# Order of evacuation, convolution taps and SiLU in the FFN loop of a hybrid decoder layer

## The chip, the cores and the metric

The kernel runs on the 8 cores of one Trainium2 chip. The batch of 4 sequences of 4096 tokens is split so that each core writes 2048 tokens; the cores don't talk to each other. The time is the device time of the slowest core in microseconds (us), for one launch.

A core has five engines with a queue of instructions each: TensorE (PE in the profile), VectorE (DVE), ScalarE (ACT), GpSimd (POOL) and SyncE (SP, which issues the transfers here).

## The reference

One decoder layer: a mixer (an SSD branch and an RWKV-7 branch side by side), then a convolutional gated FFN. The change lies in the FFN:

```
hn = _rms_norm(h, pre_ffn_norm[l])
u = _causal_dwconv(hn @ ffn_w_up[l], ffn_conv_w[l], ffn_conv_b[l])
gate, val = jnp.split(u, 2, axis=-1)
f = (jax.nn.silu(gate) * val) @ ffn_w_down[l]
h = h + _rms_norm(f, post_ffn_norm[l])
```

The model width is 1024, the FFN width 2816 for each of gate and value, and the depthwise causal convolution has 3 taps over time with a bias.

## The kernel before

The program has two parts. The first, some 3,850 us, is the mixer over 32 chunks of 128 tokens; it writes `h` to a scratch tensor `hscr`. The change doesn't touch it. After a barrier the FFN weights are loaded and cast to bf16, and the FFN runs over 8 blocks (`tb`) of 256 tokens.

Channels lie on partitions and tokens along the free dimension. The 22 groups of 128 channels are taken in pairs, `fp` from 0 to 10, `j` being the member of the pair and `gv` gate or value. The helpers for one pair are:

- `A_pe(fp)`, called A(fp) below: the up-projection, 32 matmuls of 256 columns into two PSUM banks, `pub[0]` and `pub[1]` (one for each `j`). There is no second pair of banks, so it can't start before the previous pair's banks were copied out.
- `A_rest(fp)`: two ScalarE copies of the banks into `U[q]` (the evacuation; `q` is `fp % 2`); two small VectorE copies which put the last two tokens of the block before in front of `U` and save the last two of this one in `carry`; four ScalarE activations which write `cacc` = the third tap times `U` plus the bias.
- `B_nonpe(fp)`: eight VectorE scalar_tensor_tensor instructions (stt), four for each of the other two taps, added into `cacc`; then SiLU of the gate on ScalarE into `sgt`; then the product with the value on VectorE, into `actT` in bf16.
- `B_pe(fp)`, called B(fp) below: the down-projection, 8 matmuls of 512 columns, which have `actT` as the stationary operand and add to the four banks `pf` over all pairs of a block.

`U`, `cacc`, `sgt` and `actT` have two buffers each. The first pair of a block is prepared by A(0) and `A_rest(0)`; the loop then issues A(fp+1), `B_nonpe(fp)`, B(fp), `A_rest(fp+1)`.

Every engine takes its instructions in the order in which the program issues them to it. A scheduler class, `Sched`, puts a semaphore wait ahead of an instruction for each buffer it reads or writes that was last written or read elsewhere. It tracks whole buffers, so that all of `U[q]` is one thing: the ScalarE taps wait for the carry copy into it. Waits between instructions of TensorE are left out; those between instructions of ScalarE or of VectorE are made.

After the pairs 3 and 7 a generator (`prep_sub`) prepares half of the next block's input: a load of `h`, Square with sum on ScalarE, a small VectorE and a GpSimd instruction, a scaled copy on ScalarE (`hbB`), 8 transposes on TensorE into `pT`, and a VectorE copy into `hnB`. The last block has none. At the end of a block the four banks `pf` are copied to `fo` by ScalarE, normalised, added to `h` and stored.

All instructions go through helpers, and so the profile shows the helpers' lines: L353 matmul, L356 transpose, L344 activation, L334 scalar_tensor_tensor, L325 tensor_tensor, L350 VectorE copy, L362 transfers. Tiles tell them apart.

Of the kernel before, what the change touches and what calls it, by code (L numbers as in the profile page):

```python
# [9 lines left out]
ALU = mybir.AluOpType  # L10
# [250 lines left out]
def build_nc():  # L261
# [10 lines left out]
    try:  # L272
      with ExitStack() as st:
# [30 lines left out]
        def sb(name, shape, dt, stack=st):  # L304
            return TB(stack.enter_context(nc.sbuf_tensor("sb_" + name, shape, dt)), name)
# [11 lines left out]
        def _xrw(r, w):  # L317
            r = rd(*r)
            w = rd(*w)
            rr = [x for x in r if id(x) not in PSB]  # L320
            ww = list(w) + [x for x in r if id(x) in PSB and x not in w]
            return rr, ww
# [4 lines left out]
        def ts(eng, o, a, s1, s2, op0, op1, r, w):  # L327
            if s2 is None:
                S.op(eng, lambda e: e.tensor_scalar(out=o, in0=a, scalar1=s1, scalar2=None, op0=op0), *_xrw(r, w))
            else:  # L330
                S.op(eng, lambda e: e.tensor_scalar(out=o, in0=a, scalar1=s1, scalar2=s2, op0=op0, op1=op1), *_xrw(r, w))  # L331

        def stt(eng, o, a, s, b, op0, op1, r, w):
            S.op(eng, lambda e: e.scalar_tensor_tensor(out=o, in0=a, scalar=s, in1=b, op0=op0, op1=op1), *_xrw(r, w))  # L334

        def act(o, a, func, r, w, bias=None, scale=None, accum=None):
            kw = {}
            if bias is not None:
                kw["bias"] = bias
            if scale is not None:  # L340
                kw["scale"] = scale
            if accum is not None:
                kw["accum_out"] = accum
            S.op("act", lambda e: e.activation(out=o, in_=a, func=func, **kw), *_xrw(r, w))  # L344

        def cp(eng, o, a, r, w):
            if eng == "act":
                act(o, a, AF.Copy, r, w)
            else:
                S.op(eng, lambda e: e.tensor_copy(out=o, in_=a), *_xrw(r, w))  # L350

        def mm(o, l, rh, start, stop, r, w):
            S.op("pe", lambda e: e.matmul(out=o, lhsT=l, rhs=rh, start=start, stop=stop, skip_group_check=True), *_xrw(r, w))  # L353
# [10 lines left out]
        def v3(ap, a):  # L364
            return ap.rearrange("p (a b) -> p a b", a=a)

        par = sb("par", [128, NPAR], F32)
# [20 lines left out]
        def P(name, c):  # L388
            return par[:, PC[name] + c:PC[name] + c + 1]
# [14 lines left out]
        with ExitStack() as stA:  # L404
# [12 lines left out]
            with ExitStack() as stS:  # L417
# [8 lines left out]
                for k in range(8):  # L426
                    load_rows(D["win"][:, k * 3336:(k + 1) * 3336], 3336,
                              lambda stg, k=k: (ts("dve", Win[:, k, :], stg[:, 0:3336], P("g1", k), None,
                                                   ALU.mult, None, (stg, par), (Win,)) if k % 2 == 0 else
                                                act(Win[:, k, :], stg[:, 0:3336], AF.Copy, (stg, par), (Win,), scale=P("g1", k))))  # L430
                ts("pool", Win[:, :, 2816:3328], Win[:, :, 2816:3328], 0.5, None, ALU.mult, None, (Win,), (Win,))
                for k in range(8):
                    load_rows(D["wout"][:, k * 1024:(k + 1) * 1024], 1024,
                              lambda stg, k=k: cp("act", Wout[:, k, :], stg[:, 0:1024], (stg,), (Wout,)))
# [526 lines left out]
        TBK = 256  # L961
        NTB = NT_MAIN * TT // TBK
        with ExitStack() as stB:
# [6 lines left out]
            with ExitStack() as stS:  # L970
# [17 lines left out]
                for k in range(8):  # L988
                    for hf in range(2):
                        load_rows2(D["wup"][:, k * 5632 + hf * 2816:k * 5632 + (hf + 1) * 2816], 2816,  # L990
                                   lambda stg, n, k=k, hf=hf: cast_up(stg, n, k, hf))
# [10 lines left out]
            U = [sb("U%d" % q, [128, 2, 2, 2 + TBK], F32, stB) for q in range(2)]  # L1002
            cacc = [[sb("cacc%d_%d" % (q, gv), [128, 2, TBK], F32, stB) for gv in range(2)] for q in range(2)]
# [33 lines left out]
            def prep_gen(tb):  # L1037
                for sub in range(2):
                    prep_sub(TT + tb * TBK + sub * TT, tb % 2, sub, hnB[tb % 2], 2 + sub * TT)
                    yield  # L1040
# [3 lines left out]
            for tb in range(NTB):  # L1044
                q2 = tb % 2
                pgen = prep_gen(tb + 1) if tb + 1 < NTB else None
                pf = [[pool_banks[0], pool_banks[1]], [pool_banks[2], pool_banks[3]]]
                pub = [pool_banks[4], pool_banks[5]]

                def A_pe(fp):  # L1050
                    for j in range(2):
                        f = 2 * fp + j
                        for gv in range(2):
                            col = gv * 2816 + f * 128
                            for k in range(8):
                                mm(pub[j][:, gv * TBK:(gv + 1) * TBK], Wup[:, k, col:col + 128], hnB[q2][:, k, 2:2 + TBK], k == 0, k == 7,
                                   (WupB[k][gv], hnB[q2]), (pub[j],))

                def A_rest(fp):
                    q = fp % 2  # L1060
                    Uq = U[q]
                    for j in range(2):
                        cp("act", Uq[:, j, :, 2:2 + TBK], v3(pub[j][:], 2), (pub[j],), (Uq,))
                    f0 = 2 * fp
                    cp("dve", Uq[:, :, :, 0:2], carry[:, f0:f0 + 2, :, :], (carryB[fp],), (Uq,))
                    cp("dve", carry[:, f0:f0 + 2, :, :], Uq[:, :, :, TBK:TBK + 2], (Uq,), (carryB[fp],))
                    ca = cacc[q]
                    for j in range(2):
                        for gv in range(2):
                            ch = gv * 22 + f0 + j  # L1070
                            act(ca[gv][:, j, :], Uq[:, j, gv, 2:2 + TBK], AF.Identity, (Uq, par), (ca[gv],), bias=P("fcb", ch),
                                scale=P("fcw", ch * 3 + 2))

                def B_nonpe(fp):
                    q = fp % 2
                    Uq = U[q]
                    ca = cacc[q]
                    f0 = 2 * fp
                    for k in range(2):
                        for j in range(2):  # L1080
                            for gv in range(2):
                                ch = gv * 22 + f0 + j
                                stt("dve", ca[gv][:, j, :], Uq[:, j, gv, k:k + TBK], P("fcw", ch * 3 + k), ca[gv][:, j, :], ALU.mult, ALU.add,
                                    (Uq, par, ca[gv]), (ca[gv],))
                    act(sgt[q][:], ca[0][:], AF.Silu, (ca[0],), (sgt[q],))
                    tt("dve", actT[q][:], sgt[q][:], ca[1][:], ALU.mult, (sgt[q], ca[1]), (actT[q],))

                def B_pe(fp):
                    q = fp % 2
                    a3 = actT[q]  # L1090
                    for j in range(2):
                        f = 2 * fp + j
                        for sub in range(2):
                            for hf in range(2):
                                mm(pf[sub][hf][:], a3[:, j, sub * TT:(sub + 1) * TT], Wdown[:, f, hf * 512:(hf + 1) * 512], f == 0, f == 21,
                                   (a3, WdB[f // 3]), (pf[sub][hf],))

                A_pe(0)
                A_rest(0)
                for fp in range(11):  # L1100
                    if fp + 1 < 11:
                        A_pe(fp + 1)
                    B_nonpe(fp)
                    B_pe(fp)
                    if fp + 1 < 11:
                        A_rest(fp + 1)
                    if pgen is not None and fp in (3, 7):
                        next(pgen, None)
                for sub in range(2):
                    for hf in range(2):  # L1110
                        cp("act", fo[sub][:, hf * 512:(hf + 1) * 512], pf[sub][hf][:], (pf[sub][hf],), (fo[sub],))
                if pgen is not None:
                    for _ in pgen:
                        pass
                for sub in range(2):
                    fq = fo[sub]
                    o4 = 4 * sub
                    act(junkF[:], fq[:], AF.Square, (fq,), (junkF, fsm), accum=fs[:, o4:o4 + 1])
                    ts("dve", fs[:, o4 + 2:o4 + 3], fs[:, o4:o4 + 1], 1.0 / 1024, 1e-6, ALU.mult, ALU.add, (fsm,), (fsm,))
                    rsqrt_small(fs[:, o4 + 3:o4 + 4], fs[:, o4 + 2:o4 + 3], 1, (fsm,), (fsm,))  # L1120
                    stt("dve", fq[:], fq[:], fs[:, o4 + 3:o4 + 4], pfn[:], ALU.mult, ALU.mult, (fq, fsm, pfn), (fq,))
                    tt("dve", fq[:], fq[:], hld[q2][:, sub, :], ALU.add, (fq, hld[q2]), (fq,))
                    r0 = tb * TBK + sub * TT
                    last.append(dma("sp", out[r0:r0 + TT, :], fq[:], "ost%d" % sub, (fq,), (outB,)))
# [31 lines left out]
```

How the kernel before makes its waits and increments, by code:

```python
    def _emit_waits(self, eng, acc):  # L61
        for semkey, val in acc.items():
            h = self._sem_handle(semkey)
            self.prog[eng].append(lambda e, h=h, val=val: e.wait_ge(h, val))
            k = self.known[eng]
            if k.get(semkey, 0) < val:
                k[semkey] = val
            if semkey in self.sems:
                sn = self.snap.get((semkey, val))
                if sn:
                    for kk, vv in sn.items():
                        if k.get(kk, 0) < vv:
                            k[kk] = vv
# [20 lines left out]
    def op(self, eng, fn, reads=(), writes=()):  # L94
        self._deps(eng, reads, writes)
        self.cnt[eng] += 1
        n = self.cnt[eng]
        h = self.sems[eng]
        self.prog[eng].append(lambda e, fn=fn, h=h: fn(e).then_inc(h, 1))
        tok = (eng, n, eng)
        sn = dict(self.known[eng])
        sn[eng] = n
        self.snap[(eng, n)] = sn
        self._mark(tok, reads, writes)
        return tok
# [1 line left out]
    def dma(self, queue, fn, semkey, reads=(), writes=()):  # L107
        if semkey not in self.dma_sems:
            self.dma_sems[semkey] = self.stack.enter_context(self.nc.semaphore("d_" + semkey))
            self.dma_cnt[semkey] = 0
        self._deps(queue, reads, writes)
        self.dma_cnt[semkey] += 16
        val = self.dma_cnt[semkey]
        h = self.dma_sems[semkey]
        self.prog[queue].append(lambda e, fn=fn, h=h: fn(e).then_inc(h, 16))
        tok = (semkey, val, "dma")
        self._mark(tok, reads, writes)
        return tok
```

## Time and profile before

| what | value |
|---|---|
| median of 3 runs | 4747.69 us (4746.97 to 4750.13) |
| the profiled execution | 4747.84 us |
| its span on the slowest core (core 3) | 4746.3 us |
| spans of all 8 cores | 4728.2 to 4746.3 us |
| busy share: PE, DVE, ACT, POOL | 50%, 53%, 34%, 2% |
| mean granted TensorE clock, core 3 | 0.659 |
| one FFN block (from B(0) to the next B(0)) | 102.30 us |

The span is the time between the first and the last instruction of a core in the profiled execution. Busy time counts an engine's instructions without their waits. Idle time is put down to the semaphore that ended it. The granted clock is 1.00 at 2.4 GHz and 0.50 at 1.2 GHz. The duration of a group of matmuls goes to the end of the last one and overlaps the start of the next group a little; the distance between starts is the better measure of a rate.

### The profile page before, as it was taken

What the parts mean: (1) busy time and instruction counts of PE and PEld (TensorE: products, weight loads), DVE (VectorE), ACT (ScalarE), POOL (GpSimd) and SP (SyncE); (2) the same over time, 40 slices, a digit from 0 to 9 for tenths busy, and PEclk for the clock granted to TensorE, in tenths of its full rate; (3) what the DMA queues carried; (4) which work ended last, traced back from release to release, by engine and by line L of the source; (5) the groups of instructions that cost most, each with busy time, mean ns of one, the idle gap of its engine ahead of it and who ended that gap; (6) DMA issues with size and microseconds to landing.
All of it is one profiled execution on the core that took longest, in us unless ns stands there. A gap on an engine that the chain in (4) does not pass through costs nothing.

```text
span 4746.3 us, 57945 instructions; the slowest of 8 cores (4728.2 to 4746.3 us)
## 1 busy us (share of the span) xinstructions
PE 2381.2 (50%) x19759; PEld 1811.1 (38%) x19759; DVE 2494.4 (53%) x4892; ACT 1593.7 (34%) x2828; POOL 108.2 (2%) x164
## 2 busy tenths in 40 slices
PE   1455555555555444544444444444444316776776
PEld 1444444444444333333323333333333214444444
DVE  1556556556555555554455555445555414555555
ACT  2333333333333322322232232223223234444454
POOL 1000000000000000000000000000000000000000
PEclk9565666666665656666666566665666558888888
DMA  5000000000000000000000000000000180000000
GB/s 180 10 5 5 10 5 5 5 10 5 5 14 1 14 14 1 14 14 14 14 14 14 1 14 14 14 14 14 14 1 14 37 282 14 32 19 23 19 19 18
DMA packets 21458, 110.99 MB, mean 23 GB/s; under 512 B 2608, under 2 KB 2736, under 8 KB 17072
## 3 DMA queue, kind: packets, MB, share of 16 engines
q1 hardware_dynamic: 21168, 107.29, 6.6%
q8 instruction: 162, 2.65, 0.2%
q14 instruction: 128, 1.05, 0.1%
HBM read 89.98 MB, written 17.30 MB: 23 GB/s over the span
## 4 chain that ended last, share of the span: by engine, by line
DVE 30%; PE 29%; ACT 18%; issue 14%; DMA 5%; POOL 2%; DVEq 1%; ACTq 0%; SPq 0%; POOLq 0%
PE ps_pb L353 26%; DVE sb_B L325 4%; DVE sb_AC L334 4%; ACT sb_B L344 3%; ACT L344 2%; DVE sb_cacc L334 2%; ACT sb_cacc L344 2%; DVE sb_PPm L350 2%; ACT sb_AC L344 2%; DVE sb_AKs L325 2%; ACT sb_xb L344 2%; DMA sb_xt<-x_in 1%; DVE sb_AC L331 1%; DVE sb_B L334 1%; PE ps_pTR L356 1%
## 5 line engine op out<-in xcount | busy, mean ns | idle before, releaser
L353 PE MATMUL ps_pb<-sb_xT,sb_Win 128*128 128x131 bf16 x5632 | 513.7, 268 | 1.3 <-POOL sb_xT L350 1.3
L353 PEld LDWEIGHTS ps_pb<-sb_xT,sb_Win 128*128 128x128 bf16 x5632 | 482.1, 124 | 50.4 <-issue 45.3
L353 PE MATMUL ps_pb<-sb_hnB,sb_Wup 128*128 128x256 bf16 (+1 forms) x3168 | 381.6, 280 | 21.7 <-ACT sb_U L344 18.4
L334 DVE SCALAR_TENSOR_TENSOR sb_cacc<-sb_U,sb_par,sb_cacc 128x256 f32<-128x256 f32 x704 | 293.2, 480 | 112.3 <-ACT sb_cacc L344 111.2
L353 PEld LDWEIGHTS ps_pb<-sb_hnB,sb_Wup 128*128 128x128 bf16 x3168 | 308.6, 106 | 103.4 <-issue 36.1
L344 ACT ACTIVATE sb_UT<-sb_UTfT 128x512 bf16<-128x512 f32 x224 | 141.1, 630 | 525.4 <-PE ps_pb L353 377.3
L353 PE MATMUL ps_pb<-sb_UT,sb_PPm 128*128 128x64 bf16 x1536 | 168.1, 225 | 292.8 <-DVE sb_PPm L350 229.7
L334 DVE SCALAR_TENSOR_TENSOR sb_AC<-sb_raw,sb_par,sb_AC 128x128 f32<-128x128 f32 x768 | 269.9, 351 | 82.9 <-DVE sb_AC L334 1.6
L353 PE MATMUL ps_pb<-sb_PPm 128*128 128x128 bf16 x2560 | 301.9, 302 | 9.3 <-ACT sb_sm L344 9.3
L353 PE MATMUL ps_pb<-sb_Wdown,sb_actT 128*128 128x512 bf16 x704 | 205.2, 444 | 155.4 <-DVE sb_actT L325 154.7
L353 PEld LDWEIGHTS ps_pb<-sb_PPm 128*128 128x128 bf16 x2560 | 261.5, 143 | 32.9 <-issue 32.9
L350 DVE CAST sb_PPm<-ps_pb 128x512 bf16<-128x512 f32 x384 | 260.8, 686 | 18.4 <-PE ps_pb L353 18.4
L325 DVE TENSOR_TENSOR sb_UTfT<-sb_UTfT,ps_pb 128x512 f32<-128x512 f32 x224 | 153.8, 687 | 177.2 <-PE ps_pb L353 177.2
L353 PEld LDWEIGHTS ps_pb<-sb_UT,sb_PPm 128*128 128x128 bf16 x1536 | 107.8, 109 | 363.7 <-issue 362.7
L344 ACT ACTIVATE sb_PPm<-ps_pb 128x512 bf16<-128x512 f32 x384 | 215.2, 586 | 59.3 <-PE ps_pb L353 59.3
L356 PE MATMUL ps_pT<-sb_identb,sb_xb 128*128 128x128 bf16 x256 | 32.4, 306 | 385.6 <-ACT sb_xb L344 385.6
L344 ACT ACT_TABLE_LOAD x129 | 165.5, 1283 | 145.2 <-PE ps_pb L353 118.6
L344 ACT ACTIVATE sb_cacc<-sb_U,sb_par 128x256 f32<-128x256 f32 x352 | 182.5, 589 | 48.5 <-DVE sb_U L350 48.5
L353 PE MATMUL ps_pb<-sb_GA,sb_X 128*128 128x256 bf16 x512 | 126.4, 327 | 129.5 <-DVE sb_ABs L325 129.5
L344 ACT ACTIVATE sb_raw<-ps_pb 128x393 f32<-128x393 f32 x128 | 63.4, 495 | 371.2 <-PE ps_pb L353 371.2
L356 PEld LDWEIGHTS ps_pT<-sb_identb,sb_xb 128*128 128x128 bf16 x256 | 24.8, 138 | 396.2 <-issue 396.2
L353 PEld LDWEIGHTS ps_pb<-sb_Wdown,sb_actT 128*128 128x128 bf16 x704 | 70.4, 107 | 262.0 <-issue 215.5
(187 smaller groups left out, 4480.4 us busy)
## 6 DMA issues: line engine op xcount, KB each, us to landing
sb_stageB<-wup SPq DMA_DIRECT2D x16, 1408.0 KB, 10.5
sb_xt<-x_in SPq DMA_DIRECT2D x32, 512.0 KB, 3.9
sb_stageA<-win SPq DMA_DIRECT2D x8, 1668.0 KB, 9.7
sb_stageB<-wdown SPq DMA_DIRECT2D x7, 1536.0 KB, 10.6
sb_ht<-x_in SPq DMA_DIRECT2D x17, 512.0 KB, 4.3
hscr<-sb_ht SPq DMA_DIRECT2D x17, 512.0 KB, 2.9
sb_hld<-hscr SPq DMA_DIRECT2D x17, 512.0 KB, 3.9
out<-sb_fo SPq DMA_DIRECT2D x16, 512.0 KB, 2.7
```

The lines of the kernel that those rows point to most:

```text
L325: S.op(eng, lambda e: e.tensor_tensor(out=o, in0=a, in1=b, op=op), *_xrw(r, w))
L331: S.op(eng, lambda e: e.tensor_scalar(out=o, in0=a, scalar1=s1, scalar2=s2, op0=op0, op1=op1), *_xrw(r, w))
L334: S.op(eng, lambda e: e.scalar_tensor_tensor(out=o, in0=a, scalar=s, in1=b, op0=op0, op1=op1), *_xrw(r, w))
L344: S.op("act", lambda e: e.activation(out=o, in_=a, func=func, **kw), *_xrw(r, w))
L350: S.op(eng, lambda e: e.tensor_copy(out=o, in_=a), *_xrw(r, w))
L353: S.op("pe", lambda e: e.matmul(out=o, lhsT=l, rhs=rh, start=start, stop=stop, skip_group_check=True), *_xrw(r, w))
L356: S.op("pe", lambda e: e.transpose(out=o, in_=a, identity=ident), *_xrw(r, w))
```

## The change

The helpers `A_rest` and `B_nonpe` are cut into parts, and the parts are issued in another order. The instructions and their operands stay the same.

```diff
-                def A_rest(fp):
-                    q = fp % 2
-                    Uq = U[q]
+                def A_evac(fp):
+                    Uq = U[fp % 2]
                     for j in range(2):
                         cp("act", Uq[:, j, :, 2:2 + TBK], v3(pub[j][:], 2), (pub[j],), (Uq,))
+
+                def A_carry(fp):
+                    Uq = U[fp % 2]
                     f0 = 2 * fp
                     cp("dve", Uq[:, :, :, 0:2], carry[:, f0:f0 + 2, :, :], (carryB[fp],), (Uq,))
                     cp("dve", carry[:, f0:f0 + 2, :, :], Uq[:, :, :, TBK:TBK + 2], (Uq,), (carryB[fp],))
+
+                def A_taps(fp):
...
                     for j in range(2):
                         for gv in range(2):
                             ch = gv * 22 + f0 + j
                             act(ca[gv][:, j, :], Uq[:, j, gv, 2:2 + TBK], AF.Identity, (Uq, par), (ca[gv],), bias=P("fcb", ch),
                                 scale=P("fcw", ch * 3 + 2))
 
-                def B_nonpe(fp):
+                def B_stt(fp, k):
...
-                    for k in range(2):
-                        for j in range(2):
-                            for gv in range(2):
...
+                    for j in range(2):
+                        for gv in range(2):
+                            ch = gv * 22 + f0 + j
+                            stt("dve", ca[gv][:, j, :], Uq[:, j, gv, k:k + TBK], P("fcw", ch * 3 + k), ca[gv][:, j, :], ALU.mult, ALU.add,
+                                (Uq, par, ca[gv]), (ca[gv],))
+
+                def B_silu_mult(fp):
+                    q = fp % 2
+                    ca = cacc[q]
                     act(sgt[q][:], ca[0][:], AF.Silu, (ca[0],), (sgt[q],))
                     tt("dve", actT[q][:], sgt[q][:], ca[1][:], ALU.mult, (sgt[q], ca[1]), (actT[q],))
...
                 A_pe(0)
-                A_rest(0)
+                A_evac(0)
+                A_carry(0)
+                A_taps(0)
                 for fp in range(11):
-                    if fp + 1 < 11:
+                    nxt = fp + 1 < 11
+                    if nxt:
                         A_pe(fp + 1)
-                    B_nonpe(fp)
+                        A_evac(fp + 1)
+                    B_stt(fp, 0)
+                    if nxt:
+                        A_carry(fp + 1)
+                        A_taps(fp + 1)
+                    B_stt(fp, 1)
+                    B_silu_mult(fp)
                     B_pe(fp)
-                    if fp + 1 < 11:
-                        A_rest(fp + 1)
                     if pgen is not None and fp in (3, 7):
                         next(pgen, None)
```

## Rows read from the trace of the kernel before

**Rows 1.** The page: busy time by engine, over the whole span.

```profile
PE 2381.2 (50%) x19759; PEld 1811.1 (38%) x19759; DVE 2494.4 (53%) x4892; ACT 1593.7 (34%) x2828; POOL 108.2 (2%) x164
```

**Rows 2.** Busy time by stretch: start:end, length, busy us, granted clock, DMA.

```profile
4146.18:4248.48 102.30, 72.09 (x457) 47.42 (x457) 54.77 (x131) 50.60 (x92) 2.16 (x4) 0.87 0.06 21
4190.22:4195.46 5.24, 3.70 (x33) 3.04 (x32) 4.04 (x9) 2.43 (x5) 0.00 (x0) 1.00 0.00 0
4228.69:4232.06 3.37, 3.37 (x9) 1.14 (x10) 0.00 (x0) 0.83 (x2) 0.00 (x0) 0.50 0.00 0
```

**Rows 3.** Waits in the FFN, 3900 to 4746: us in total, times, longest.

```profile
ACT sb_sgt L344 <- DVE sb_cacc L334: 259.8, 87, 4.8
...
PE ps_pb L353 <- DVE sb_actT L325: 154.7, 67, 5.2
DVE sb_cacc L334 <- ACT sb_cacc L344: 111.2, 74, 1.9
```

**Rows 4.** Timeline, all engines, one step: start, us, instruction, count, idle before.

```profile
4211.69 2.60 PE L353 MATMUL ps_pb<-sb_hnB,sb_Wup 128*128 128x256 bf16 x17
...
4214.39 0.60 ACT L344 ACTIVATE sb_U<-ps_pb 128x512 f32<-128x512 f32 x1 [0.50 <-PE ps_pb L353]
4215.09 0.17 DVE L350 COPY sb_U<-sb_carry 128x8 f32<-128x8 f32 x1 [0.82 <-ACT sb_U L344]
4215.35 2.08 ACT L344 ACTIVATE sb_cacc<-sb_U,sb_par 128x256 f32<-128x256 f32 x4 [0.37 <-DVE sb_U L350]
...
4217.04 3.35 DVE L334 SCALAR_TENSOR_TENSOR sb_cacc<-sb_U,sb_par,sb_cacc 128x256 f32<-128x256 f32 x8 [1.51 <-ACT sb_cacc L344]
4220.09 0.63 ACT L344 ACTIVATE sb_sgt<-sb_cacc 128x512 f32<-128x512 f32 x1 [2.66 <-DVE sb_cacc L334]
4220.62 1.32 ACT L344 ACTIVATE sb_U<-ps_pb 128x512 f32<-128x512 f32 x2
4220.89 0.69 DVE L325 TENSOR_TENSOR sb_actT<-sb_sgt,sb_cacc 128x512 bf16<-128x512 f32 x1 [0.50 <-ACT sb_sgt L344]
...
4221.73 1.89 PE L353 MATMUL ps_pb<-sb_Wdown,sb_actT 128*128 128x512 bf16 x8 [1.90 <-DVE sb_actT L325]
```

**Rows 5.** Timeline of PE, 4128 to 4262: B(0), steady steps, B(10) and after.

```profile
4146.18 3.57 PE L353 MATMUL ps_pb<-sb_Wdown,sb_actT 128*128 128x512 bf16 x8 [4.24 <-DVE sb_actT L325]
...
4188.50 1.89 PE L353 MATMUL ps_pb<-sb_Wdown,sb_actT 128*128 128x512 bf16 x8 [1.54 <-DVE sb_actT L325]
4190.22 3.69 PE L353 MATMUL ps_pb<-sb_hnB,sb_Wup 128*128 128x256 bf16 x32
4195.46 1.89 PE L353 MATMUL ps_pb<-sb_Wdown,sb_actT 128*128 128x512 bf16 x8 [1.54 <-DVE sb_actT L325]
...
4228.69 3.57 PE L353 MATMUL ps_pb<-sb_Wdown,sb_actT 128*128 128x512 bf16 x8 [5.08 <-DVE sb_actT L325]
4232.06 4.31 PE L353 MATMUL ps_pb<-sb_hnB,sb_Wup 128*128 128x256 bf16 x32
...
4248.48 3.57 PE L353 MATMUL ps_pb<-sb_Wdown,sb_actT 128*128 128x512 bf16 x8 [4.25 <-DVE sb_actT L325]
4251.84 4.64 PE L353 MATMUL ps_pb<-sb_hnB,sb_Wup 128*128 128x256 bf16 x32
```

**Rows 6.** Timeline around the input preparation of pairs 3 and 7 (last row).

```profile
4169.74 2.07 ACT L344 ACTIVATE sb_cacc<-sb_U,sb_par 128x256 f32<-128x256 f32 x4 [0.37 <-DVE sb_U L350]
...
4171.73 1.04 ACT L344 ACTIVATE sb_hbB<-sb_hld 128x1024 bf16<-128x1024 f32 x1
...
4175.24 0.99 PE L356 MATMUL ps_pT<-sb_identb,sb_hbB 128*128 128x128 bf16 x8 [4.82 <-ACT sb_hbB L344]
...
4209.22 0.69 DVE L350 COPY sb_hnB<-ps_pT 128x1024 bf16<-128x1024 bf16 x1 [2.83 <-PE ps_pb L353]
```

**Rows 7.** Timeline of PE in the last block: B(0) and B(10).

```profile
4658.54 3.57 PE L353 MATMUL ps_pb<-sb_Wdown,sb_actT 128*128 128x512 bf16 x8 [4.60 <-DVE sb_actT L325]
...
4730.00 3.57 PE L353 MATMUL ps_pb<-sb_Wdown,sb_actT 128*128 128x512 bf16 x8 [5.08 <-DVE sb_actT L325]
```

More of the change, by code:

```diff
@@ L1066, in A_rest @@
                     cp("dve", carry[:, f0:f0 + 2, :, :], Uq[:, :, :, TBK:TBK + 2], (Uq,), (carryB[fp],))
+                def A_taps(fp):
+                    q = fp % 2
+                    Uq = U[q]
                     ca = cacc[q]
+                    f0 = 2 * fp
                     for j in range(2):
@@ L1078, in B_nonpe @@
                     f0 = 2 * fp
-                    for k in range(2):
-                        for j in range(2):
-                            for gv in range(2):
-                                ch = gv * 22 + f0 + j
-                                stt("dve", ca[gv][:, j, :], Uq[:, j, gv, k:k + TBK], P("fcw", ch * 3 + k), ca[gv][:, j, :], ALU.mult, ALU.add,
-                                    (Uq, par, ca[gv]), (ca[gv],))
+                    for j in range(2):
[4 more added lines that the diff above has]
+                def B_silu_mult(fp):
+                    q = fp % 2
+                    ca = cacc[q]
                     act(sgt[q][:], ca[0][:], AF.Silu, (ca[0],), (sgt[q],))
```

## The prediction

> **What bounds the kernel now.** I read the page first. Over the whole span no engine is above 53% [rows 1]. So no engine is full, and a move of work between queues pays or costs by the waits that it makes. The diff touches only the FFN loop, so I read that loop alone.
>
> The stretches come next [rows 2]. One block of 256 tokens, from the first down-projection of a block to that of the next, is 102.30 us, of which TensorE is busy 72.09, VectorE 54.77 and ScalarE 50.60. Again nobody is full. TensorE's mean granted clock there is 0.87; in the middle of a block it is 1.00 (2.4 GHz), and after the long pause at the block's end it is 0.50 (1.2 GHz).
>
> The waits of the loop [rows 3] show a ring of two engines: ScalarE's silu waits 259.8 us for the taps on VectorE, VectorE's taps wait 111.2 us for ScalarE's tap, and TensorE waits 154.7 us for `actT`. TensorE is served by the ring; it isn't in it.
>
> The timeline of one step shows the ring's pieces [rows 4]. A step is one pair of FFN blocks, `fp`. Up-projection ends at 4211.69 + 2.60 = 4214.29; the evacuation of its second half starts at 4214.39, the carry copy at 4215.09, the four ScalarE taps at 4215.35, the eight VectorE taps at 4217.04, silu at 4220.09, the product at 4220.89, the down-projection at 4221.73. Silu and the next evacuations share ScalarE: 4220.09, then 4220.62. The ring is stt, silu, evacuate next, carry, tap, stt. On TensorE it gives a step of 4195.46 - 4188.50 = 6.96 us, of which TensorE works 5.24 us at the full clock and idles for 1.54 in the record [rows 5].
>
> **What the change does, part by part.** No instruction is added or dropped. Per step the order on TensorE stays: up-projection A(fp+1), then down-projection B(fp). Two queues change. ScalarE had silu(fp), evacuate(fp+1), taps(fp+1); now it has evacuate(fp+1), taps(fp+1), silu(fp). VectorE had 8 taps(fp), product(fp), carry(fp+1); now it has 4 taps(fp), carry(fp+1), 4 taps(fp), product(fp). SP and POOL are passed by nothing: the normalisation of the next block and its load still come after fp 3 and 7.
>
> The point is what is now queued behind a wait for TensorE. Evacuate(fp+1) must wait for A(fp+1), carry(fp+1) must wait for the evacuation, taps(fp+1) for the carry copy. Before, silu(fp) and the product stood ahead of all of these, so that B(fp) never needed A(fp+1)'s results. Now silu(fp) stands behind taps(fp+1) on ScalarE, and the second half of taps(fp) behind carry(fp+1) on VectorE. B(fp) needs both. And A(fp+2) stands behind B(fp) on TensorE. So a loop closes through all three engines: A(fp+1), evacuate, carry, taps, silu(fp), product(fp), B(fp), A(fp+2). Nothing in it overlaps anything else in it.
>
> Its length from rows. From the end of A(fp+1): evacuation of the second half +0.10, carry copy +0.70, first tap +0.26, four taps until ScalarE takes the next instruction 1.99 (4169.74 to 4171.73 [rows 6]; the record says 2.07), so silu(fp) starts at +3.05. VectorE is ready earlier: its second four taps start near +1.25, and eight taps let silu start after 3.05, four of them about 3.35 x 4/8 = 1.6 sooner, so +2.7; ScalarE decides, with 0.35 us to spare. Then silu to product 0.80, product to B 0.84 [rows 4]: B(fp) starts at **4.69 us** after A(fp+1) ended. TensorE has nothing in those 4.69 us. Then B to A is 1.72 and A 3.69 at the full clock [rows 5]: 4.69 + 1.72 + 3.69 = **10.10 us** for a step, against 6.96.
>
> The first four taps of VectorE, the ScalarE evacuation of the first half, and the WAR waits cost nothing: they lie under B and A. Cover gone, the four taps would add 1.6 us; they need B + A under 1.6, which isn't near.
>
> The clock adds to it. Pauses like 4.69 stand in the trace: after 5.08 us B(10) ran at half speed (3.57 for 8) and the A behind it took 4.31; after 4.24 and 4.25 us, 3.57 again, then 4.64 [rows 5]. Granted clock of such a B: 0.50 [rows 2]. With B to A at 3.37 and A at 4.31 to 4.64 the step is 12.37 to 12.70. If the clock rose just as B ends, A would take its 3.69: 4.69 + 3.37 + 3.69 = 11.75. I take **12.4**, by the row with the pause nearest in kind (5.08, same B before it), and 11.8 to 12.7 as bounds; below them stands the full clock throughout (10.10), above them half the clock throughout: 4.69 + 3.37 + (2 x 3.37 + 0.2) = 15.0.
>
> The Trainium skill (TensorE: Matmul & The Clock Gate, section HAM oscillation) warns that matmul groups parted by waits pay the slow clock again in every round, which speaks against this change; by it the steps are 12.4, and without it 10.10. The trace's own pairs of pause and slow B say the same.
>
> Steps with normalisation (fp 3 and 7). Before, the transposes came 3.51 us after the Square on ScalarE (4171.73 to 4175.24 [rows 6]), and TensorE paused for it, 4.82 us. Now Square starts 0.53 after silu(3), the transposes would be ready 4.04 after silu; B(3) starts 1.64 after silu and, cold, lasts until 5.01. So that wait is hidden, and what stays is the eight transposes, 0.99: 1.0 us in place of a pause of 4.82. This is a gain of the new order, since TensorE is the one who is late.
>
> The block's end. B(9) starts 4.69 after A(10). Then no A is left; product(9) starts at +3.85, the eight taps(10) at +4.45, silu(10) +7.5, product +8.3, B(10) +9.15: B(9) to B(10) is 4.5 us instead of 6.96. From B(10) to the next block's B(0) it was 4248.48 - 4228.69 = 19.79: the output work, whose order is untouched. There silu(0) is now behind evacuate(1) and taps(1): counted from the first tap(0), 1.99 until the taps are issued, 1.42 for two evacuations, 0.26 to the first tap(1), 1.99 again, 5.66 in place of 4220.09 - 4215.35 = 4.74 [rows 4], so +0.9; while B(10) comes after a short pause of about 1.1 and may run at the full clock, up to 1.6 less. I set it to 0, with +-0.9.
>
> **The sum.** A block from B(0) to B(10) was 4228.69 - 4146.18 = 82.51; it becomes 9 x 12.4 + 2 x 1.0 + 4.5 = 118.1, so +35.6. Seven blocks: +249. The last has no normalisation: it was 4730.00 - 4658.54 = 71.46 [rows 7] and becomes 116.1, +44.6. Together +294. The profiled execution took 4747.84 us (span 4746.3; median 4747.69, lower by 0.15): 4747.8 + 294 = 5041.5, so **5042 us**, 6.2% slower.
>
> **Rivals.** *TensorE runs ahead (faster).* If A(fp+2) could start before B(fp), the ring would open and TensorE would set the pace at 5.24 us a step: blocks of 10 x 5.24 + 2.0 = 54.4 seven times and 52.4 once, 433 against 649 (7 x 82.51 + 71.46), so -216: **4532**. It decides once a step is under some 8.5 us, which wants the pause of 4.69 cut below about 3.2. For it: silu no longer delays the evacuations, so PSUM comes free earlier. Against it: the next block's A(0) had its banks free when the evacuations of 4220.62 ended at 4221.94, and its tokens since the copy at 4209.22, yet it started at 4232.06, behind B(10), after TensorE had idled 5.08 us for `actT` [rows 4 to 6]. TensorE keeps its order. Chance 3%. The Trainium skill (same page, section on the array's architectural detail) calls TensorE's queue a partial reorder window that pulls weight loads ahead of matmuls; read as if matmuls went too it would give this 4532, but in those rows none did.
>
> *The clock stays up.* Steps of 10.10: blocks 9 x 10.10 + 2 x 1.1 + 4.5 = 97.6 and 95.4, 779 against 649, +130: **4877**. For it: steady steps ran at 1.00 with pauses of 1.54. Against it: the slow B after 4.24 and after 5.08 us. 6%.
>
> *The clock never comes back.* Steps of 15.0: blocks 141.5 and 139.5, 1130 against 649, +481: **5229**. For it: TensorE works a smaller share of each step, 5.41 of 10.10, than the 72.09 of 102.30 of now. Against it: it then works 8 to 10 us in one piece, and in the rows A recovered within such a piece. 6%.
>
> *No net change*, some wait of the new ring not being there and the normalisation's gain making up for the rest: 2%. It would need steps of 8.5 us.
>
> **Chances.** The forecast has 83%. Its own range: steps of 11.8 and 12.7 move it by 72 steps x -0.6 and +0.3, -43 and +22; 0.2 us of error in the chain's pieces +-14; block ends +-7. So 4978 to 5085, which holds about 80% of all; I give 4975 to 5090. A measurement of this kernel tells 0.2% (9.5 us) from nothing: faster 3%, same 2%, slower 95%.
>
> **What would show it.** In the trace after: on TensorE, B idles about 4.7 us for `actT` in each step, 80 times, and A never waits for `U`; step 12 to 13 us in mid-block; B mostly 3.57; silu follows the taps on ScalarE with no idle time and no wait for `cacc`; carry copies wait for ScalarE for long, with VectorE idle; ScalarE idles for TensorE before the evacuations; span outside the FFN unchanged; mean clock of the FFN stretch below 0.87. Steps near 10.1 mean that I mis-sized the clock; A matmuls between a ready PSUM and B mean that TensorE's order was my error.

## The result and the profile after

The changed kernel takes 5026.53 us (median of 8 runs, 5025.05 to 5029.81), the kernel before 4749.07 us (8 runs, 4746.97 to 4750.51). The ratio is 1.0586, 95% interval 1.0574 to 1.0597: 5.9% slower, 277 us. The forecast was 5042 us, in a range of 4975 to 5090.

The profiled execution took 5027.71 us with a span of 5026.2 us on core 5; the rows of this section are of that core. First a block of 256 tokens and one step, as start:end, length, busy us of PE, PEld, DVE, ACT, POOL, granted clock, DMA share and GB/s:

```profile
4077.32:4213.88 136.56, 84.43 (x456) 50.46 (x457) 53.23 (x132) 50.56 (x91) 2.16 (x4) 0.77 0.04 16
4226.26:4239.25 12.99, 8.31 (x40) 4.89 (x41) 4.19 (x12) 3.80 (x7) 0.00 (x0) 0.76 0.01 1
```

Against [rows 2], a block grew from 102.30 to 136.56 us. VectorE and ScalarE do the same work in it, since nothing but order changed: they are busy 53.23 and 50.56 us (54.77 and 50.60 before), and one VectorE tap takes 0.48 us in both kernels. TensorE is busy for longer, 84.43 in place of 72.09, though it runs the same matmuls: the granted clock is 0.77 in place of 0.87.

The waits of the FFN stretch, 3900 to 5026, longest in total first (us in total, times, longest):

```profile
ACT sb_U L344 <- PE ps_pb L353: 548.8, 146, 7.7
DVE sb_U L350 <- ACT sb_U L344: 441.5, 73, 7.7
PE ps_pb L353 <- DVE sb_actT L325: 397.5, 88, 7.2
...
ACT sb_sgt L344 <- DVE sb_cacc L334: 29.8, 8, 3.7
```

In [rows 3] silu waited for VectorE 259.8 us in 87 waits; now it does so 8 times only, once a block, for the last pair, which has no successor. In its place stand three waits that follow each other: ScalarE for TensorE, VectorE for ScalarE, TensorE for VectorE. That is the new loop, read off a list. TensorE waits for `U` only 7 times, at the start of a block, as it did before.

One step, all engines, in order of time:

```profile
4229.62 4.95 PE L353 MATMUL ps_pb<-sb_hnB,sb_Wup 128*128 128x256 bf16 x32
...
4234.67 0.60 ACT L344 ACTIVATE sb_U<-ps_pb 128x512 f32<-128x512 f32 x1 [1.17 <-PE ps_pb L353]
4235.37 0.17 DVE L350 COPY sb_U<-sb_carry 128x8 f32<-128x8 f32 x1 [7.67 <-ACT sb_U L344]
4235.64 2.08 ACT L344 ACTIVATE sb_cacc<-sb_U,sb_par 128x256 f32<-128x256 f32 x4 [0.37 <-DVE sb_U L350]
...
4235.73 1.67 DVE L334 SCALAR_TENSOR_TENSOR sb_cacc<-sb_U,sb_par,sb_cacc 128x256 f32<-128x256 f32 x4
4237.63 0.62 ACT L344 ACTIVATE sb_sgt<-sb_cacc 128x512 f32<-128x512 f32 x1
4238.41 0.69 DVE L325 TENSOR_TENSOR sb_actT<-sb_sgt,sb_cacc 128x512 bf16<-128x512 f32 x1 [1.02 <-ACT sb_sgt L344]
...
4239.25 3.45 PE L353 MATMUL ps_pb<-sb_Wdown,sb_actT 128*128 128x512 bf16 x8 [4.68 <-DVE sb_actT L325]
4242.54 3.69 PE L353 MATMUL ps_pb<-sb_hnB,sb_Wup 128*128 128x256 bf16 x32
```

A ends at 4229.62 + 4.95 = 4234.57. Evacuation +0.10, carry +0.80, first tap +1.07, silu +3.06, product +3.84, B +4.68. In [rows 4] silu stood ahead of the next evacuation and waited for nothing but its own taps. Here it has no idle time ahead of it, so it took its turn as soon as the ScalarE taps of the next pair were issued; its last VectorE tap had ended at 4235.73 + 1.67 = 4237.40, before silu started at 4237.63.

TensorE alone: the first step of a block, its last two down-projections, the next block's B(0), and a step with the transposes:

```profile
4077.32 3.57 PE L353 MATMUL ps_pb<-sb_Wdown,sb_actT 128*128 128x512 bf16 x8 [6.81 <-DVE sb_actT L325]
4080.69 4.34 PE L353 MATMUL ps_pb<-sb_hnB,sb_Wup 128*128 128x256 bf16 x32
4089.71 3.57 PE L353 MATMUL ps_pb<-sb_Wdown,sb_actT 128*128 128x512 bf16 x8 [4.68 <-DVE sb_actT L325]
...
4188.78 3.57 PE L353 MATMUL ps_pb<-sb_Wdown,sb_actT 128*128 128x512 bf16 x8 [4.68 <-DVE sb_actT L325]
4193.15 3.57 PE L353 MATMUL ps_pb<-sb_Wdown,sb_actT 128*128 128x512 bf16 x8 [0.79 <-DVE sb_actT L325]
...
4213.88 3.57 PE L353 MATMUL ps_pb<-sb_Wdown,sb_actT 128*128 128x512 bf16 x8 [6.83 <-DVE sb_actT L325]
...
4250.92 3.57 PE L353 MATMUL ps_pb<-sb_Wdown,sb_actT 128*128 128x512 bf16 x8 [4.68 <-DVE sb_actT L325]
4254.28 1.06 PE L356 MATMUL ps_pT<-sb_identb,sb_hbB 128*128 128x128 bf16 x8
```

In mid-block the pause is 4.68 us in each step, where [rows 5] has 1.54. The transposes follow B without a wait of their own, where [rows 6] has 4.82.

One thing is needed to read the times of the experiments: in some of their executions one or two pairs of neighbouring cores had a lower granted clock and took some 10 to 80 us longer than the others, the time is that of the slowest core, and only the ratio of run 8 leaves such executions (two) out.

### The profile page after: what moved, and what is told of

It reads as the page before. It is cut to its first block, busy times and chain, and to the rows that moved or that the text cites. A ratio compares the mean times of both kernels' runs of the same rounds, so it can differ in the third digit from the quotient of the medians.

```text
span 5026.2 us, 57595 instructions; the slowest of 8 cores (5007.9 to 5026.2 us)
## 1 busy us (share of the span) xinstructions
PE 2473.6 (49%) x19759; PEld 1829.3 (36%) x19759; DVE 2482.7 (49%) x4892; ACT 1595.9 (32%) x2828; POOL 108.3 (2%) x164
## 4 chain that ended last, share of the span: by engine, by line
PE 35%; DVE 30%; ACT 16%; issue 12%; DMA 5%; POOL 2%; DVEq 1%; ACTq 0%; SPq 0%; POOLq 0%
PE ps_pb L353 32%; DVE sb_B L325 4%; DVE sb_AC L334 4%; ACT sb_B L344 3%; ACT L344 2%; DVE sb_cacc L334 2%; ACT sb_AC L344 2%; DVE sb_AKs L325 2%; DVE sb_PPm L350 2%; ACT sb_xb L344 1%; DMA sb_xt<-x_in 1%; DVE sb_AC L331 1%; DVE sb_B L334 1%; PE ps_pTR L356 1%; ACT sb_PPm L344 1%
## 5 line engine op out<-in xcount | busy, mean ns | idle before, releaser
L353 PE MATMUL ps_pb<-sb_Wdown,sb_actT 128*128 128x512 bf16 x704 | 308.5, 618 | 397.5 <-DVE sb_actT L325 397.5
L353 PEld LDWEIGHTS ps_pb<-sb_Wdown,sb_actT 128*128 128x128 bf16 x704 | 91.1, 138 | 570.8 <-issue 570.8
L344 ACT ACTIVATE sb_U<-ps_pb 128x512 f32<-128x512 f32 x176 | 105.0, 596 | 551.0 <-PE ps_pb L353 548.8
L350 DVE COPY sb_U<-sb_carry 128x8 f32<-128x8 f32 x88 | 15.2, 172 | 441.5 <-ACT sb_U L344 441.5
```

## The experiments

The edits of the runs 1, 5 and 7 are shown against the kernel before, written with the helpers of the changed kernel; the others are against the changed kernel. Each ratio is to the kernel before, measured beside the run.

**1. The evacuation alone ahead of silu.**

```diff
                     if nxt:
                         A_pe(fp + 1)
+                        A_evac(fp + 1)
                     B_stt(fp, 0)
                     B_stt(fp, 1)
                     B_silu_mult(fp)
                     B_pe(fp)
                     if nxt:
-                        A_evac(fp + 1)
                         A_carry(fp + 1)
                         A_taps(fp + 1)
```

> Only the evacuation of the next pair is issued ahead; silu and the product of this pair stand ahead of the carry copies and the ScalarE taps of the next. Theory (a loop through TensorE, whose length is what stands on ScalarE between the end of A(fp+1) and silu(fp)): silu waits for one evacuation, 0.10 + 0.53, product 0.80 later, B 0.84 later, so B idles about 2.3 us in a steady step (1.54 before, 4.68 in the changed kernel), the step is about 7.7 us at the full clock and up to 8.6 where the clock falls, 4800 to 4860 us in all. Rival (it is VectorE's order, carry copies in the middle of its taps, that costs): VectorE's order is that of the kernel before, so 4749.

Measured 4876.91 us (4 runs, 4871.82 to 4898.88), ratio 1.0281 (1.0254 to 1.0308). The step (core 3):

```profile
4236.65 0.60 ACT L344 ACTIVATE sb_U<-ps_pb 128x512 f32<-128x512 f32 x1 [1.17 <-PE ps_pb L353]
4237.14 0.62 ACT L344 ACTIVATE sb_sgt<-sb_cacc 128x512 f32<-128x512 f32 x1
...
4238.77 1.89 PE L353 MATMUL ps_pb<-sb_Wdown,sb_actT 128*128 128x512 bf16 x8 [2.22 <-DVE sb_U L350]
```

The pause is 2.22 us (2.3 expected). The row names the carry copy as what ended it; `actT`, which B reads, is written by the product just ahead of that copy on VectorE (4237.93). VectorE's order is that of the kernel before, and the kernel is 128 us slower all the same, so VectorE's order isn't the whole cause. The total missed its range by 17 us; the spans of six cores of the profiled execution, 4831.5 to 4842.0, are inside it, those of cores 2 and 3 (4868.8 and 4872.4) are not. The steps were 7.64 and 9.30 us in turn (4191.16, 4198.80, 4208.10), and 9.30 is above the 8.6 expected: after the same pause of 2.22 us B took 1.89 us in one step and 2.58 in the next, with 4.71 for the A behind it.

**2. VectorE's interleave taken back.**

```diff
                     B_stt(fp, 0)
+                    B_stt(fp, 1)
                     if nxt:
                         A_carry(fp + 1)
                         A_taps(fp + 1)
-                    B_stt(fp, 1)
                     B_silu_mult(fp)
```

> The changed kernel, but with all eight VectorE taps of this pair ahead of the carry copies of the next; ScalarE's order is that of the changed kernel. Theory (ScalarE's order alone closes the loop): VectorE's taps lie under TensorE's work in either order, B idles 4.68 us again, 5027 within 5 us. Rival (the interleave on VectorE costs): 4750 to 4860, as in the run with the evacuation alone.

Measured 5041.12 us (4 runs, 5028.15 to 5069.41), ratio 1.0621 (1.0585 to 1.0657). The median is outside the expected 5 us; the profiled execution, 5028.15, is inside, and its B waits 4.60 us in place of 4.68. The interval holds the changed kernel's 1.0586. So beside ScalarE's new order VectorE's half of the change neither costs nor helps: ScalarE's order alone makes the loop. Most of the 0.08 us is the product, which starts 0.72 after silu here (4237.21 to 4237.93) and 0.78 in the changed kernel.

**3. ScalarE's taps put back behind silu.**

```diff
                     if nxt:
                         A_carry(fp + 1)
-                        A_taps(fp + 1)
                     B_stt(fp, 1)
                     B_silu_mult(fp)
+                    if nxt:
+                        A_taps(fp + 1)
                     B_pe(fp)
```

> The changed kernel, but silu of this pair stands ahead of the four ScalarE taps of the next; the carry copies stay in the middle of VectorE's taps. Theory: the second path of the loop (evacuation, carry copy, last four VectorE taps, silu) is only 0.35 us shorter than the one through ScalarE's taps, so B idles about 4.35 us and the time falls by 80 x 0.33, to about 5000 (4985 to 5020). Rival (only ScalarE's taps ahead of silu cost): B idles about 2.3 us as with the evacuation alone, 4800 to 4860.

Measured 5011.80 us (4 runs, 5001.56 to 5042.85), ratio 1.0562 (1.0526 to 1.0598). The step:

```profile
4239.40 0.60 ACT L344 ACTIVATE sb_U<-ps_pb 128x512 f32<-128x512 f32 x1 [1.17 <-PE ps_pb L353]
4240.10 0.17 DVE L350 COPY sb_U<-sb_carry 128x8 f32<-128x8 f32 x1 [6.79 <-ACT sb_U L344]
...
4240.45 1.67 DVE L334 SCALAR_TENSOR_TENSOR sb_cacc<-sb_U,sb_par,sb_cacc 128x256 f32<-128x256 f32 x4
4241.81 0.63 ACT L344 ACTIVATE sb_sgt<-sb_cacc 128x512 f32<-128x512 f32 x1 [1.82 <-DVE sb_cacc L334]
...
4243.45 3.29 PE L353 MATMUL ps_pb<-sb_Wdown,sb_actT 128*128 128x512 bf16 x8 [4.15 <-DVE sb_actT L325]
```

Now silu waits for VectorE, 1.82 us, and the pause is 4.15. The second path is there, and it is 0.53 us shorter, not 0.35. Run 1 differs from this run in VectorE's order alone, and this run is 135 us slower: without ScalarE's half, VectorE's half does cost. Runs 2 and 3 together: each half of the interleave closes the long loop by itself, and to take back one of them leaves the other. Only without both (run 1) is the loop shorter, and it is gone only when the evacuation, too, is behind silu (the kernel before).

**4. TensorE two ahead, in the changed kernel.**

```diff
                 A_taps(0)
+                A_pe(1)
                 for fp in range(11):
                     nxt = fp + 1 < 11
                     if nxt:
-                        A_pe(fp + 1)
                         A_evac(fp + 1)
+                    if fp + 2 < 11:
+                        A_pe(fp + 2)
                     B_stt(fp, 0)
```

> The changed kernel's orders on ScalarE and VectorE, but on TensorE A(fp+2) is issued ahead of B(fp), so that A(fp+1) is finished a whole A and B before its results stand ahead of silu(fp). Theory (the loop is closed only by TensorE's order, A(fp+2) behind B(fp)): the loop opens; B never idles for long, the clock stays at 1.00 in mid-block, and the step is bounded by VectorE's own queue, carry copy 0.27, four taps with silu 1.98, product 0.80, 0.61, four taps 1.67, about 5.3 us; 10 x 5.3 + 3 for the transposes in place of 82.5 per block: 4540 (4510 to 4600). Rival (what costs is that ScalarE and VectorE disturb each other or wait for each other in this order, whatever TensorE does): above 4749.

Measured 4589.59 us (4 runs, 4570.70 to 4613.34), ratio 0.9665 (0.9621 to 0.9709): 3.4% faster than the kernel before, 437 us less than the changed kernel, by an edit which moves only TensorE's instructions. TensorE, core 3:

```profile
4187.34 1.89 PE L353 MATMUL ps_pb<-sb_Wdown,sb_actT 128*128 128x512 bf16 x8
4189.06 3.69 PE L353 MATMUL ps_pb<-sb_hnB,sb_Wup 128*128 128x256 bf16 x32
4192.59 1.89 PE L353 MATMUL ps_pb<-sb_Wdown,sb_actT 128*128 128x512 bf16 x8
...
4197.85 1.89 PE L353 MATMUL ps_pb<-sb_Wdown,sb_actT 128*128 128x512 bf16 x8
4200.19 0.61 PE L356 MATMUL ps_pT<-sb_identb,sb_hbB 128*128 128x128 bf16 x8 [0.45 <-ACT sb_hbB L344]
4200.67 3.69 PE L353 MATMUL ps_pb<-sb_hnB,sb_Wup 128*128 128x256 bf16 x32
4206.95 3.36 PE L353 MATMUL ps_pb<-sb_Wdown,sb_actT 128*128 128x512 bf16 x8 [2.59 <-DVE sb_actT L325]
```

A step is 4192.59 - 4187.34 = 5.25 us, without idle time: B doesn't wait, and neither does A. The same orders on ScalarE and VectorE which cost 277 us with one A ahead are now worth 160 us. The step with the transposes was sized too low: 4206.95 - 4197.85 = 9.10, which is 3.85 more than 5.25, where 1.5 was allowed. There are 14 such steps; 2.35 x 14 = 33 us is about the distance (31 us) from the expected 4540 to the lowest run, 4571.

**5. TensorE two ahead, in the kernel before.**

```diff
                 A_taps(0)
+                A_pe(1)
                 for fp in range(11):
-                    if nxt:
-                        A_pe(fp + 1)
                     B_stt(fp, 0)
                     B_stt(fp, 1)
                     B_silu_mult(fp)
-                    B_pe(fp)
                     if nxt:
                         A_evac(fp + 1)
                         A_carry(fp + 1)
                         A_taps(fp + 1)
+                    if fp + 2 < 11:
+                        A_pe(fp + 2)
+                    B_pe(fp)
```

> The kernel before's orders on ScalarE and VectorE, with A(fp+2) issued ahead of B(fp) on TensorE. Theory (before, TensorE served a ring of silu, evacuate, carry, tap, taps on ScalarE and VectorE and was not in it): the ring stays 6.96 us, B starts later by one A but nothing waits for it, so the same as before within 0.5% (4725 to 4775); the gain of two ahead comes only together with the changed order. Rival (TensorE's order alone is worth the gain of the previous run): about 4540.

Measured 4731.13 us (4 runs, 4730.36 to 4733.63), ratio 0.9960 (0.9945 to 0.9974), 19 us less than the kernel before. TensorE, core 1:

```profile
4194.03 3.69 PE L353 MATMUL ps_pb<-sb_hnB,sb_Wup 128*128 128x256 bf16 x32 [1.23 <-ACT sb_U L344]
4197.56 1.89 PE L353 MATMUL ps_pb<-sb_Wdown,sb_actT 128*128 128x512 bf16 x8
4201.00 3.69 PE L353 MATMUL ps_pb<-sb_hnB,sb_Wup 128*128 128x256 bf16 x32 [1.55 <-ACT sb_U L344]
```

The step stays 4201.00 - 4194.03 = 6.97 us; B has no wait and A waits 1.55 us for `U` instead. TensorE was outside the ring, and what it does earlier nobody needs earlier. So the 160 us of run 4 come from neither edit alone: the new order alone costs 277, two ahead alone saves 19, and the gain needs both.

**6. Matmuls without use in the pause.**

```diff
                         A_pe(fp + 1)
                         A_evac(fp + 1)
+                        for _ in range(14):
+                            mm(pTR[:].bitcast(F32), identb[:], Wdown[:, 0, 0:512], True, True, (identb, WdB[0]), (pTR,))
```

> The changed kernel with 14 more matmuls of 512 columns (3.0 us at the full clock) on TensorE behind each A(fp+1), whose result in a spare PSUM bank nobody reads. They add work to TensorE only in its idle 4.68 us. Theory (of the added time of a step, 12.24 - 6.96, 3.1 is the loop and 2.1 the clock): TensorE never rests for more than 1.7 us, the clock stays at 1.00 in mid-block, the step is 10.1 us, and the time is 5027 - 72 x 2.1 = about 4875 (4860 to 4900). Rival (the clock falls anyhow, or the slow matmuls have another reason): no faster than 5027, and slower if the added matmuls run at half speed, 6.0 us in place of 4.68, +1.3 a step, about 5130.

Measured 4888.35 us (4 runs, 4885.33 to 4918.93), ratio 1.0304 (1.0273 to 1.0335): 138 us less than the changed kernel, with more work. TensorE and the granted clock of the stretch:

```profile
4180.42 1.89 PE L353 MATMUL ps_pb<-sb_Wdown,sb_actT 128*128 128x512 bf16 x8 [1.65 <-DVE sb_actT L325]
4182.15 3.69 PE L353 MATMUL ps_pb<-sb_hnB,sb_Wup 128*128 128x256 bf16 x32
4185.89 2.97 PE L353 MATMUL ps_pTR<-sb_Wdown,sb_identb 128*128 128x512 bf16 x13
4190.50 1.89 PE L353 MATMUL ps_pb<-sb_Wdown,sb_actT 128*128 128x512 bf16 x8 [1.64 <-DVE sb_actT L325]
```

```profile
4180.42:4231.98 51.56, 42.55 (x274) 26.33 (x279) 21.81 (x58) 21.13 (x38) 0.54 (x1) 1.00 0.03 11
```

The rows show 13 of each 14 added matmuls, whose results nobody reads. The step is 4190.50 - 4180.42 = 10.08 us (10.10 was worked out for the full clock), and the clock is 1.00. So the changed kernel's mean step in a full block, 12.24 us (worked out below), is 10.08 for the loop and 2.16 for the clock. The time came out 13 us above the expected 4875, since the first step of each block is still slow (4167.72 to 4180.42, 12.70): its B follows the pause at the block's end, at half the clock. That leaves 64 steps in place of 72, and 64 x 2.16 = 138.

**7 and 8. A version built on run 4.** All 88 pairs form one sequence, so that the next block's first A, evacuation and taps are issued before the block ends, and output work and input preparation are laid between the pairs:

```diff
-            for tb in range(NTB):
+            for g in range(NG):
+                tb, fp = divmod(g, 11)
...
+                if g + 1 < NG:
+                    A_evac(g + 1)
+                if g + 2 < NG:
+                    A_pe(g + 2)
+                B_stt(g, 0)
+                if g + 1 < NG:
+                    A_carry(g + 1)
+                    A_taps(g + 1)
+                B_stt(g, 1)
+                B_silu(g)
+                for h in hooks.get((fp, 1), ()):
+                    h()
+                B_mult(g)
+                B_pe(g)
+                for h in hooks.get((fp, 2), ()):
+                    h()
```

The hooks are the pieces (Square, the small scalar operations, scaling, sum, load, scaled copy, transposes, copy out).

> A version built on the run with TensorE two ahead: the pairs of all blocks form one sequence, so that A, evacuation and taps of the next block's first pairs are issued before the end of this block; the output work (Square, scaling, sum) and the input preparation are spread over the following pairs in small pieces. Theory: a block is then 11 steps of 5.3 us plus what the extra work adds on the busiest queue, VectorE (2 x 1.29, 2 x 1.23 and 2 x 0.69 us, about 6), about 65 us in place of 102.3: 8 x -37, about 4450 (4420 to 4500). Rival (the output work at the block's end can't be hidden, since the down-projection's banks are needed at once): no better than the run with two ahead, about 4540.

Measured 4524.97 us (4 runs, 4509.00 to 4543.64), ratio 0.9538 (0.9504 to 0.9572). Better than run 4, and 25 us above the range. A block was 4221.94 - 4149.81 = 72.13 us and not 65. Waits from 4149 to 4222, such a block and the first wait of the next (us in total, times, longest):

```profile
PE ps_pb L353 <- ACT sb_U L344: 4.5, 2, 2.6
PE ps_pb L353 <- ACT sb_junkF L344: 4.2, 2, 2.1
PE ps_pb L353 <- DVE sb_actT L325: 3.9, 4, 1.3
ACT sb_junkF L344 <- DMA sb_hld<-hscr: 3.8, 1, 3.8
```

TensorE waits 12.6 us, of which 2.1 belong to the next block, and all of it is for ScalarE or for what ScalarE feeds. Square waited 3.8 us for its load, and the evacuations behind it in ScalarE's queue waited with it. Run 8 has the same loop, with a third input buffer and the pieces at other pairs:

> The version across blocks, with its remaining waits taken out: the load of the next block's input is issued in pair 0 into a third buffer (before, Square waited up to 4.4 us for it); at most one extra ScalarE instruction group of 1.3 us per pair, behind silu, where ScalarE has 5.3 - 4.0 = 1.3 us to spare; VectorE's extra pieces stand ahead of the product, where it waits 0.9 us for silu; the four copies of the down-projection's banks are shared by ScalarE and VectorE and stand just ahead of the product of the next pair 0. Theory (TensorE's 5.26 us a step is the bound, the 72.1 us of a block in the version before were waits of these kinds): 11 x 5.3 + 0.9 for the transposes + about 2 = 61 to 63 us a block, 8 x -10, so about 4430 (4415 to 4470). Rival (ScalarE and VectorE have too little left to take the extra work without delaying the steps, 54 and 55 us of work in a block of 62): at best 4500.

Measured 4437.36 us (5 runs, 4431.37 to 4507.06), ratio 0.9335 (0.9315 to 0.9356): 6.6% faster than the kernel before, inside the expected range and below the rival's 4500. Core 3, a stretch of a block and 1.20 us more, and the B(0) at either end of the block:

```profile
4185.23:4246.90 61.67, 60.45 (x462) 44.03 (x463) 53.69 (x137) 48.80 (x91) 2.48 (x4) 1.00 0.10 35
```

```profile
4185.23 1.89 PE L353 MATMUL ps_pb<-sb_Wdown,sb_actT 128*128 128x512 bf16 x8 [0.24 <-ACT sb_fo L344]
...
4245.70 1.89 PE L353 MATMUL ps_pb<-sb_Wdown,sb_actT 128*128 128x512 bf16 x8 [0.28 <-ACT sb_fo L344]
```

A block is 4245.70 - 4185.23 = 60.47 us. TensorE is busy for 98% of the stretch (60.45 of 61.67 us) at the full clock, so in this version TensorE is what bounds a block; in [rows 2] no engine was near that.

## Why the prediction was right

**The loop.** B was to start 4.69 us after A ended; it starts 4.68 after. Every piece stands where it was put: silu +3.05 and +3.06, product +3.85 and +3.84. That ScalarE decides and VectorE is ready 0.35 us before was right in kind; run 3, which opens that path, gives 0.53.

**TensorE keeps its order.** The rival of 4532 wanted A(fp+2) to pass B(fp). In the rows above every A stands behind its B. Issued in that order (run 4), it gives 4571 in its lowest run, so the rival's mechanism is real, and it was only the change that didn't contain it. One reading of mine was off: I gave TensorE 5.24 us of work in a step of 6.96, but in [rows 2] the stretch of 5.24 us runs from A to the next B and holds the pause (TensorE is busy 3.70 of it). The work of a step with a pause is the 1.72 + 3.69 = 5.41 that I used in the sum, so the forecast doesn't rest on the misreading. The rival does, and there 5.24 is near all the same: without a pause run 4 has 5.25 from B to B.

**The clock.** 12.4 us a step was taken between 11.8 and 12.7; measured 12.24 in a full block, (4188.78 - 4077.32 - 1.3 for the transposes) / 9. The mean was inside my bounds, but single steps weren't: in that block they go from 11.62 to 13.00, and in the last block one took 11.41. Where A took 4.96, the clock came back later than after any of the pauses in [rows 5]. In others it came back while B still ran (B of 3.20 to 3.46), which is earlier than my lowest case, where it came back as B ended (11.75). Long and short steps mix in a block, and their mean fell near 12.4 because they offset each other; nothing in the prediction foresaw that, so this part of the hit is luck. Run 6 shows that the clock is a term of its own, 2.16 us. Neither of the two rivals on it held in the changed kernel; the one of 4877 is near what run 6 measured with the clock kept up (4888).

**The sum, term by term.** From B(0) to B(10) a block took 115.83 us against the forecast 118.1: steps 9 x -0.16 = -1.4, the two groups of transposes 1.3 in place of 2.0, B(9) to B(10) 4.37 in place of 4.5. From B(10) to the next B(0) it took 20.73 against 19.79 before, +0.94; I had counted +0.9 and then set it to 0, because B(10) might have run at the full clock. It ran at half, after a pause of only 0.79. The last block took 113.0 against 116.1, which is +41.5 on the kernel before. Together 7 x (115.83 - 82.51) + 41.5 + 7 x 0.94 = 281, and the profiled spans differ by 5026.2 - 4746.3 = 280. The forecast was 294: 16 and 3 us too much in the blocks, 7 too little at their ends.

The Trainium skill (TensorE: Matmul & The Clock Gate, HAM oscillation) has the same picture, matmul groups parted by waits that start slow each time; the trace agrees, with a granted clock of 0.50 for the B after a pause of 4.68 us (4226.26 to 4229.62).

## What to carry to other kernels

An instruction issued earlier on its engine brings its wait along, and everything behind it in that queue then waits too (here the evacuation's wait for TensorE, with silu behind it). Before moving one, follow the ring: if what it waits for stands, on its own engine, behind something that waits for you, the overlap becomes a serial loop. The order of the engine that feeds the ring must move first (here TensorE two ahead), and then the same interleave pays: 160 us gained, where it cost 277.

## What the runs showed of the hardware

The granted clock has a third value here besides 1.00 and 0.50. In run 4 the profiled execution had cores 6 and 7 at spans of 4600.8 and 4611.6 us, the other six at 4555.6 to 4569.6. Core 7, TensorE, and its clock:

```profile
4235.17 2.27 PE L353 MATMUL ps_pb<-sb_Wdown,sb_actT 128*128 128x512 bf16 x8
4237.27 4.37 PE L353 MATMUL ps_pb<-sb_hnB,sb_Wup 128*128 128x256 bf16 x32
4241.47 2.28 PE L353 MATMUL ps_pb<-sb_Wdown,sb_actT 128*128 128x512 bf16 x8
```

```profile
4231.00:4243.50 12.50, 12.50 (x81) 8.67 (x80) 5.99 (x16) 8.76 (x16) 0.54 (x1) 0.81 0.00 1
```

The clock is 0.81, and a step is 4241.47 - 4235.17 = 6.30 us in place of 5.25. Lower mean clocks came in pairs of neighbouring cores (0 and 1, 2 and 3, 4 and 5, 6 and 7, in different executions). The Trainium skill (TensorE: Matmul & The Clock Gate, Part 1: The HAM clock gate) tells of a peak-current limit at 13/16 of the clock for a whole die. The value agrees, 13/16 = 0.81. The whole die doesn't: in this execution the cores 4 and 5 of the same die ran most of their A's in 3.69 us, as at the full clock, and in the profiled execution of run 8 the cores 0 and 1 had 0.81 from 4160 to 4190 while 2 and 3 had 1.00. What sets it off wasn't tried.

What this clock costs depends on whether TensorE is in the loop. In the profiled execution of the kernel before, core 5 had 0.81 from 4590.82 to 4604.76, and its step there is 4604.76 - 4597.79 = 6.97 us, the same as at the full clock (6.96): the slower B and A only shorten TensorE's pause, to 0.50 from 1.54. In run 4, where TensorE has no pause, the step grows from 5.25 to 6.30 us.
